# Eight tiles of gate weights ahead of the query weights, and two gate copies moved behind the fourth group of picks

## The chip, the cores and the metric

The kernel runs on all 8 cores of one Trainium2 chip. Each core computes 64 of the 512 positions; the cores do not exchange data. The metric is the device time of the slowest core, in microseconds (us), as the median of several runs. Engines are named as in the profile: PE is TensorE, PEld its weight load, DVE is VectorE, ACT is ScalarE, POOL is GpSimd, SP is SyncE, whose queue issues the plain DMAs.

## The reference

One layer of a streaming encoder, in float32, on x of 512 x 2048 with a conditioning vector c of 2048.

```python
cond = jax.nn.silu(c)
mod = cond @ w_ada[l] + b_ada[l]
shift1, scale1, gate1, shift2, scale2, gate2 = jnp.split(mod, N_MOD, axis=-1)
...
x = x + gate1[:, None, :] * (merged @ w_out[l])
h2 = modulate(rms_norm(x, norm2_g[l]), shift2, scale2)
x = x + gate2[:, None, :] * peer_ffn(h2, w_query[l], sub_keys[l], expert_down[l], expert_up[l])
```

`merged` is the gated sum of a chunked attention branch and a pooling branch. `peer_ffn` makes queries q = h2 @ w_query, scores them against two sets of 128 sub-keys for each of 8 heads, takes the best 16 of each and then the best 16 of their 256 sums. Each token thereby picks 128 of 16384 experts with softmax weights. For each pick the row of `expert_down` is dotted with h2, goes through Gelu and the weight, and scales the row of `expert_up`; the scaled rows are added.

## The kernel before

**The stream.** All dense weights lie in HBM as one list of 194 tiles of 128 x 2048 float32 (1 MB), in the order of the table `GROUPS` (line 56). SP's queue loads them one after the other into a ring of 12 slots (`RING`); the load of tile n waits until PE has used tile n - 12 (`tile_used`, line 297). PE's `product` (line 353) waits for a tile, does its four fp32 products of 512 columns into one PSUM bank (each shows as two matmul instructions in the profile, so a tile is eight) and counts `tile_used` up. Every engine's program is an order written out by hand, so `GROUPS` and the order of the `product` calls have to agree.

**The end of the stream.** Behind the output projection PE makes shift2 and scale2 (four groups of eight tiles), from which `mod_columns` makes columns; ACT and DVE then make h2 (lines 726 and 902), which the query products need. Then come `query_0` and `query_1` (tiles 162 to 177), and `gate2_0` and `gate2_1` (tiles 178 to 193). Between the tiles of `query_1` and `gate2_0` PE runs, in pieces, the transposes of the query rows (`query_columns`), the sub-key scores (`sub_scores`) and the transposes of h2 into `h2_rows` (line 613). ACT copies sums and scores out of PSUM (lines 735, 739, 741). DVE's `choose(0)` and `choose(1)` pick the experts of each half of the heads; the first lets POOL begin with the gathers of down rows.

**The gather stage.** Each core has 64 picks (two halves of the heads lie on the two halves of the 128 partitions). `GATHERS` (line 85) is POOL's fixed order: twelve down rows, then by turns four up rows and four down rows. Each gather fetches one row of 8 KB for each partition; rows whose weight is zero get a number out of bounds and are skipped. Down rows have 11 buffers: seven homes in memory that is free by then, and four slots of the ring; the down rows 7 to 10 wait for the use of tiles 182 to 185 (line 327). Up rows have the other eight slots and wait for tiles 186 to 193 (line 345). Before the first up row of each group of four POOL also waits for `ups_chosen`. DVE makes a dot product for each down row (line 999), after four of them ACT runs Gelu on them (line 759), DVE multiplies by the weights and makes the up row numbers (lines 986 to 991), ACT makes four diagonal matrices `diag` (line 765; three buffers of four), and PE adds the scaled up rows into banks 0 and 1 (line 624).

**The gate.** The sums of gate2 lie in banks 2 and 3, begun by `gate_bias` (line 370), four small matmuls. ACT copies them to `gate` (line 756), once `tile_used` has reached the end of each half. DVE waits for both copies only at the very end (line 1005), where it multiplies the gate with the sums and adds x.

```python
for g in range(2):
    act.wait_ge(tile_used, END[f"gate2_{g}"])
    act.activation(gate[:, g, :], bank[2 + g][:, :], ACT.Copy).then_inc(gate2_ready, 1)
for k in range(PICK_GROUPS):
    act.wait_ge(dots_done, PER * (k + 1))
```

Of the kernel before, what the change touches and what calls it, by code (L numbers as in the profile page):

```python
# [27 lines left out]
ACT = mybir.ActivationFunctionType  # L28
# [33 lines left out]
FIRST, END, COUNT = {}, {}, dict(GROUPS)  # L62
_n = 0
for _name, _tiles in GROUPS:
# [45 lines left out]
def build(nc, stream, vec_in, gate_in, x_rows, pool_w, keys_t, down, up, out):  # L110
    ctx = ExitStack()
    with ctx:
        def sem(name):
            return ctx.enter_context(nc.semaphore(name))
# [4 lines left out]
        def at(name, shape, off, dt=F32):  # L119
            size = 4  # L120
            for n in shape[1:]:
                size *= n
            assert BASE + off + size <= LIMIT, (name, off, size)
            return nc.alloc_sbuf_tensor_at(name, shape, dt, offset=BASE + off)
# [13 lines left out]
        gate = at("gate", [P, 2, BANK], o + 12 * KB)  # L138
# [61 lines left out]
        DIAGS = 3  # L200
# [7 lines left out]
        def v(name):  # L208
            return vec[:, VCOL[name]]
# [22 lines left out]
        bank = [*low_banks, *(h2_rows[:, b * BANK:(b + 1) * BANK] for b in range(4))]  # L232
# [12 lines left out]
        tile_used = sem("tile_used")  # L245
# [22 lines left out]
        gate1_ready, gate2_ready = sem("gate1_ready"), sem("gate2_ready")  # L268
# [22 lines left out]
        with nc.Block() as block:  # L291
# [60 lines left out]
            def _(pe):  # L352
                def product(name, b, lhs, t0=0, t1=None, opened=False):

                    count = COUNT[name]
                    for t in range(t0, count if t1 is None else t1):
                        n = FIRST[name] + t
                        pe.wait_ge(tile_landed[n % RING], 16 * (n // RING + 1))
                        w = slot[n % RING][:, :].rearrange("p (c h n) -> p c h n", c=2, h=2)
                        for c in range(2):  # L360
                            cc = 2 * t + c
                            for h in range(2):
                                mm = pe.matmul(bank[b][h * T:(h + 1) * T, :], lhs(cc), w[:, c, h, :],  # L363
                                               start=(cc == 0 and not opened), stop=(cc == 2 * count - 1))
                        mm.then_inc(tile_used, 1)
# [4 lines left out]
                def gate_bias(b, row):  # L370

                    for h in range(2):
                        r = row + h
                        pe.matmul(bank[b][h * T:(h + 1) * T, :],
                                  gate_rows[:, BANK + r * T:BANK + (r + 1) * T], gate_rows[:, 0:BANK],
                                  start=True, stop=False)
# [189 lines left out]
                mod_columns(1, 4)  # L566


                def h2_own(cc):
                    return h2_t[:, cc, 0:T]  # L570

                for cc in range(C):
                    pe.wait_ge(*((h2_odd, cc // 2 + 1) if cc % 2 else (h2_even, cc // 2 + 1)))
                    if cc % 2:
                        product("query_0", 0, h2_own, t0=cc // 2, t1=cc // 2 + 1)
# [3 lines left out]
                def query_columns(b):  # L579

                    pe.wait_ge(qr_copied, b + 1)
                    for j in range(4):
                        mm = pe.transpose(bank[4 + 2 * b][:, j * P:(j + 1) * P],
                                          q_rows[b][:, j * P:(j + 1) * P], ident)
                    mm.then_inc(qrt_done, 1)

                def sub_scores(b):

                    pe.wait_ge(qrt_copied, b + 1)
                    for j in range(4):  # L590
                        for h in range(2):
                            head = 4 * b + 2 * h + j // 2
                            mm = pe.matmul(bank[5 + 2 * b][h * T:(h + 1) * T, j * NK:(j + 1) * NK],
                                           qr_t[b][:, j, h * T:(h + 1) * T], keys[:, 2 * head + j % 2, :],
                                           start=True, stop=True)
                    mm.then_inc(sub_done, 1)

                product("query_1", 1, h2_own, t1=2)
                query_columns(0)
                product("query_1", 1, h2_own, t0=2, t1=4)  # L600
                pe.wait_ge(keys_landed, 16)
                sub_scores(0)
                product("query_1", 1, h2_own, t0=4)
                gate_bias(2, 4)
                product("gate2_0", 2, cond_lhs, t1=1, opened=True)
                query_columns(1)
                product("gate2_0", 2, cond_lhs, t0=1, t1=3, opened=True)
                sub_scores(1)
                product("gate2_0", 2, cond_lhs, t0=3, t1=5, opened=True)

                pe.wait_ge(sub_copied, 2)
                for cc in range(C):
                    mm = pe.transpose(h2_rows[:, cc * P:(cc + 1) * P], h2_t[:, cc, :], ident)
                mm.then_inc(h2r_done, 1)
                product("gate2_0", 2, cond_lhs, t0=5, opened=True)
                gate_bias(3, 6)
                product("gate2_1", 3, cond_lhs, opened=True)


                pe.wait_ge(qr_copied, 2)  # L620
# [20 lines left out]
            def _(act):  # L641
# [102 lines left out]
                def top_weights(b):  # L744
                    act.wait_ge(top_ready, b + 1)
                    w = weight[:, 2 * b:2 * b + 2, :]
                    act.activation(w, w, ACT.Exp).then_inc(top_exp, 1)
# [3 lines left out]
                top_weights(0)  # L751
                query_scores(1)
                top_weights(1)
                for g in range(2):
                    act.wait_ge(tile_used, END[f"gate2_{g}"])
                    act.activation(gate[:, g, :], bank[2 + g][:, :], ACT.Copy).then_inc(gate2_ready, 1)
                for k in range(PICK_GROUPS):
                    act.wait_ge(dots_done, PER * (k + 1))
                    act.activation(gelus[:, PER * k:PER * (k + 1)], dots[:, PER * k:PER * (k + 1)],  # L759
                                   ACT.Gelu).then_inc(gelu_done, 1)  # L760
                    act.wait_ge(acts_ready, k + 1)
                    if k >= DIAGS:
                        act.wait_ge(ups_done, PER * (k - DIAGS + 1))
                    for n in range(PER):
                        act.activation(diag[k % DIAGS][:, n, :], v("token"), ACT.Identity,  # L765
                                       scale=acts[:, PER * k + n:PER * k + n + 1]).then_inc(diag_ready, 1)

            @block.vector
            def _(dve):
# [332 lines left out]
```

## Time and profile before

| | |
|---|---|
| median of 3 runs | 865.99 us (865.36 to 866.68) |
| the profiled execution, its own time | 867.93 us |
| its span on the slowest core, core 7 | 866.1 us |
| spans of the cores | 851.0 to 866.1 us |
| median span of cores 0 to 3, of cores 4 to 7 | 852.0, 862.8 us |
| PE busy | 577.7 us (67%) |
| DVE, ACT, POOL busy | 218.5, 62.1, 128.0 us |
| DMA moved | 276.52 MB, mean 319 GB/s |

[...] A timeline row gives start, duration, engine, line, operation, output <- inputs, count, and in brackets how long the engine was idle before it and what ended the wait. In the rows of the chain of waits a piece of the chain has its start, its length and what it was.

### The profile page before, as it was taken

The numbers are of one execution on the slowest core, as the hardware profiler recorded it, in microseconds if no ns is written. First come the engines' busy times: TensorE is split into PE (matmuls) and PEld (weight loads), VectorE is DVE, ScalarE is ACT, GpSimd is POOL, SyncE is SP. The second block draws the span as 40 slices with busy tenths as digits, with TensorE's granted clock in tenths as the row PEclk, the third lists the DMA queues.
The fourth block names the chain that finished last, engine by engine and source line by source line (L and its number), as shares of the span: only waits on it lengthen the run. The fifth ranks groups of instructions, "written<-read, shape, count | busy, mean of one in ns | idle before, by whom it ended". The sixth has DMA issues, their size and how long they took to land.

```text
span 866.1 us, 5893 instructions; the slowest of 8 cores (851.0 to 866.1 us)
## 1 busy us (share of the span) xinstructions
PE 577.7 (67%) x2352; PEld 185.4 (21%) x2352; DVE 218.5 (25%) x393; ACT 62.1 (7%) x155; POOL 128.0 (15%) x132
## 2 busy tenths in 40 slices
PE   4866587977866667666665666676564564567767
PEld 1211142422311111121111112222111121122223
DVE  1000011030000010000100001079109856658881
ACT  0200020011000000010000001010001100001110
POOL 0000000000000000000000000013006745455731
PEclk9999999999999999999899999998767787698989
DMA  9999999999999999999999999999947999888962
GB/s 284 339 341 341 338 342 342 340 337 341 342 342 339 341 346 340 334 343 345 343 334 338 344 342 330 345 345 338 328 160 228 343 330 338 291 278 282 368 259 88
DMA packets 47419, 276.52 MB, mean 319 GB/s; under 512 B 13298, under 2 KB 13554, under 8 KB 13818
## 3 DMA queue, kind: packets, MB, share of 16 engines
q1 hardware_dynamic: 28960, 207.64, 70.5%
q0 software_dynamic: 18432, 68.51, 23.3%
q8 instruction: 18, 0.29, 0.1%
q14 instruction: 9, 0.07, 0.0%
HBM read 341.32 MB, written 0.52 MB: 395 GB/s over the span
## 4 chain that ended last, share of the span: by engine, by line
DMA 83%; PE 10%; issue 2%; POOL 1%; SPq 1%; another core or an unknown queue 1%; DVE 0%; ACT 0%; POOLq 0%; DVEq 0%
DMA slot<-stream 67%; DMA slot<-up,up_rows 10%; PE bank L624 5%; PE bank L363 4%; DMA home_last<-down,expert 3%; DMA home_mod<-down,expert 3%; PE bank L438 2%; SPq L298 1%; POOL slot L334 0%; POOL slot L346 0%; DVE x L1010 0%; DVE gate L1009 0%; ACT L759 0%; POOL home_keys L334 0%
## 5 line engine op out<-in xcount | busy, mean ns | idle before, releaser
L363 PE MATMUL bank<-slot,cond_rep 128*64 128x512 f32 x768 | 206.7, 667 | 120.3 <-DMA slot<-stream 120.2
L624 PE MATMUL bank<-slot,diag 128*64 128x512 f32 x512 | 137.0, 696 | 76.4 <-DMA slot<-up,up_rows 76.4
L363 PE MATMUL bank<-slot,h_t 128*64 128x512 f32 x448 | 106.3, 602 | 46.6 <-DMA slot<-stream 45.5
L363 PEld LDWEIGHTS bank<-slot,cond_rep 128*64 128x64 f32 x768 | 51.6, 147 | 267.3 <-DMA slot<-stream 180.4
L334 POOL DMA_INDIRECT home_xr<-down,expert x6 | 6.1, 1012 | 581.5 <-DVE expert L973 580.2
L624 PEld LDWEIGHTS bank<-slot,diag 128*64 128x64 f32 x512 | 46.5, 161 | 167.7 <-issue 163.9
L346 POOL DMA_INDIRECT slot<-up,up_rows x64 | 63.3, 988 | 109.5 <-PE bank L624 48.7
L363 PEld LDWEIGHTS bank<-slot,h_t 128*64 128x64 f32 x448 | 28.8, 136 | 119.4 <-DMA slot<-stream 66.6
L795 DVE TENSOR_TENSOR small<-h_rows,vec 128x8 f32<-128x8 f32 x8 | 1.0, 165 | 172.2 <-PE h_rows L382 172.2
L363 PE MATMUL bank<-slot,m_t 128*64 128x512 f32 x128 | 31.0, 605 | 17.7 <-DMA slot<-stream 17.7
L999 DVE CUSTOM_DVE_ANT_0 products_a<-slot,h_rows 128x2048 f32<-128x2048 f32 x11 | 25.1, 2286 | 16.4 <-DMA slot<-down,expert 16.4
L438 PE MATMUL bank<-slot,h_t 128*128 128x512 f32 x64 | 27.8, 594 | 1.1 <-DMA slot<-stream 1.1
L888 DVE TENSOR_TENSOR gate<-gate,bank 128x512 f32<-128x512 f32 x2 | 1.4, 688 | 97.6 <-PE bank L363 97.6
L999 DVE CUSTOM_DVE_ANT_0 products_b<-slot,h_rows 128x2048 f32<-128x2048 f32 x11 | 25.1, 2284 | 0.3 <-DMA slot<-down,expert 0.2
L334 POOL DMA_INDIRECT slot<-down,expert x22 | 21.8, 989 | 9.6 <-issue 4.6
L363 PE MATMUL bank<-slot,yp_t 128*64 128x512 f32 x64 | 15.5, 604 | 9.1 <-DMA slot<-stream 9.1
L363 PE MATMUL bank<-slot,y_t 128*64 128x512 f32 x64 | 15.5, 604 | 9.0 <-DMA slot<-stream 9.0
L873 DVE TENSOR_TENSOR merged<-ga,bank 128x512 f32<-128x512 f32 x2 | 1.4, 689 | 68.7 <-PE bank L363 68.7
L765 ACT ACTIVATE diag<-vec,acts 128x64 f32<-128x64 f32 x64 | 17.0, 336 | 3.8 <-DVE acts L986 3.8
L363 PEld LDWEIGHTS bank<-slot,m_t 128*64 128x64 f32 x128 | 7.9, 136 | 40.2 <-DMA slot<-stream 30.0
L657 ACT ACTIVATE mod_row<-bank 128x512 f32<-128x512 f32 x8 | 4.8, 601 | 157.6 <-PE bank L363 157.6
L438 PEld LDWEIGHTS bank<-slot,h_t 128*128 128x128 f32 x64 | 12.0, 190 | 17.0 <-issue 14.1
(174 smaller groups left out, 334.2 us busy)
## 6 DMA issues: line engine op xcount, KB each, us to landing
slot<-stream SPq DMA_DIRECT2D x194, 1024.0 KB, 33.8
xr<-x_rows SPq DMA_DIRECT2D x1, 1024.0 KB, 13.4
pool_wt<-pool_w SPq DMA_DIRECT2D x1, 1024.0 KB, 31.6
keys<-keys_t SPq DMA_DIRECT2D x1, 1024.0 KB, 34.0
slot<-up,up_rows POOLq DMA_INDIRECT x64, 17.3
vec<-vec_in SPq DMA_DIRECT2D x1, 488.5 KB, 3.4
slot<-down,expert POOLq DMA_INDIRECT x22, 26.0
out<-x SPq DMA_DIRECT2D x1, 256.0 KB, 2.1
```

What stands on the lines that cost most here:

```text
L298: sp.dma_start(slot[n % RING][:, :], stream[n]).then_inc(tile_landed[n % RING], 16)
L334: pool.indirect_dma_start(down_row[s][:, :], None, down, bass.IndirectOffsetOnAxis(ap=expert[:, column(n):column(n) + 1], axis=0), bounds_ ...
L346: pool.indirect_dma_start(up_row[s][:, :], None, up, bass.IndirectOffsetOnAxis(ap=up_rows[:, n:n + 1], axis=0), bounds_check=N_EXPERTS - 1 ...
L363: mm = pe.matmul(bank[b][h * T:(h + 1) * T, :], lhs(cc), w[:, c, h, :], start=(cc == 0 and not opened), stop=(cc == 2 * count - 1))
L438: mm = pe.matmul(bank[2 + h][:, :], h_t[:, cc, :], w[:, c, h, :], start=(cc == 0), stop=(cc == C - 1))
L624: mm = pe.matmul(bank[g][h * T:(h + 1) * T, :], diag[n // PER % DIAGS][:, n % PER, :], rows[:, h * BANK:(h + 1) * BANK], start=(n == 0), s ...
L657: act.activation(mod_row[k][:, g, :], bank[b0 + g][:, :], ACT.Copy).then_inc(rows_copied, 1)
L765: act.activation(diag[k % DIAGS][:, n, :], v("token"), ACT.Identity, scale=acts[:, PER * k + n:PER * k + n + 1]).then_inc(diag_ready, 1)
L795: ins = dve.tensor_tensor(dst[:, 8 * g:8 * g + 8].rearrange("p (h n) -> p n h", h=2), blocks(b0 + g, 4)[:, :, 0:P:T], bias[:, 8 * g:8 * g ...
L873: dve.tensor_tensor(merged_g(g), ga[:, g, :], bank[g][:, :], ALU.mult).then_inc(wba_read, 1)
L888: dve.tensor_tensor(gate[:, g, :], gate[:, g, :], bank[2 + g][:, :], ALU.mult).then_inc(out_read, 1)
L999: dve.tensor_tensor_reduce(products[n % 2][:, :], down_row[s][:, :], h2_rows[:, :], 1.0, 0.0, ALU.mult, ALU.add, accum_out=dots[:, n:n + 1 ...
```

## The change

Three edits. The stream's table puts gate2_0 ahead of query_0. PE's program does the bias and all eight tiles of gate2_0 right behind the last `mod_columns`, before it waits for h2; in the places where pieces of gate2_0 were run between the query transposes, scores and h2 transposes, it runs the pieces of gate2_1. The query tiles thereby become tiles 170 to 185; gate2_1 keeps 186 to 193. ACT copies both halves of the gate inside the loop over groups, behind the diagonals of group k = DIAGS = 3, instead of ahead of the loop.

```diff
-          ("query_0", 8), ("query_1", 8), ("gate2_0", 8), ("gate2_1", 8)]
+          ("gate2_0", 8), ("query_0", 8), ("query_1", 8), ("gate2_1", 8)]
@@ PE, behind mod_columns(1, 4)
+                gate_bias(2, 4)
+                product("gate2_0", 2, cond_lhs, opened=True)
+
                 def h2_own(cc):
@@ PE, behind the queries
                 product("query_1", 1, h2_own, t0=4)
-                gate_bias(2, 4)
-                product("gate2_0", 2, cond_lhs, t1=1, opened=True)
+                gate_bias(3, 6)
+                product("gate2_1", 3, cond_lhs, t1=1, opened=True)
                 query_columns(1)
-                product("gate2_0", 2, cond_lhs, t0=1, t1=3, opened=True)
+                product("gate2_1", 3, cond_lhs, t0=1, t1=3, opened=True)
                 sub_scores(1)
-                product("gate2_0", 2, cond_lhs, t0=3, t1=5, opened=True)
+                product("gate2_1", 3, cond_lhs, t0=3, t1=5, opened=True)
 
                 pe.wait_ge(sub_copied, 2)
                 for cc in range(C):
                     mm = pe.transpose(h2_rows[:, cc * P:(cc + 1) * P], h2_t[:, cc, :], ident)
                 mm.then_inc(h2r_done, 1)
-                product("gate2_0", 2, cond_lhs, t0=5, opened=True)
-                gate_bias(3, 6)
-                product("gate2_1", 3, cond_lhs, opened=True)
+                product("gate2_1", 3, cond_lhs, t0=5, opened=True)
@@ ACT
                 top_weights(1)
-                for g in range(2):
-                    act.wait_ge(tile_used, END[f"gate2_{g}"])
-                    act.activation(gate[:, g, :], bank[2 + g][:, :], ACT.Copy).then_inc(gate2_ready, 1)
                 for k in range(PICK_GROUPS):
...
                                        scale=acts[:, PER * k + n:PER * k + n + 1]).then_inc(diag_ready, 1)
+
+                    if k == DIAGS:
+                        for g in range(2):
+                            act.wait_ge(tile_used, END[f"gate2_{g}"])
+                            act.activation(gate[:, g, :], bank[2 + g][:, :], ACT.Copy).then_inc(gate2_ready, 1)
```

## Rows read from the trace of the kernel before

**Rows 1.** The page's 40 slices of 21.65 us: granted PE clock and DMA share, tenths.

```profile
PEclk9999999999999999999899999998767787698989
DMA  9999999999999999999999999999947999888962
```

**Rows 2.** Windows of core 7 around the stream's end and later.

```profile
580.00:600.00 20.00, 12.71 (x68) 5.54 (x64) 14.20 (x58) 0.83 (x2) 7.42 (x7) 0.91 1.00 343
600.00:610.00 10.00, 6.44 (x20) 1.36 (x20) 9.20 (x15) 0.60 (x1) 4.98 (x6) 0.83 0.99 336
610.00:620.00 10.00, 5.38 (x16) 1.26 (x16) 1.14 (x2) 0.00 (x0) 0.67 (x1) 0.83 1.00 333
620.00:630.00 10.00, 6.39 (x16) 1.53 (x16) 0.00 (x0) 0.00 (x0) 0.00 (x0) 0.59 0.98 322
630.00:640.00 10.00, 6.19 (x20) 1.25 (x16) 0.00 (x0) 0.00 (x0) 0.00 (x0) 0.73 0.64 247
640.00:650.00 10.00, 6.18 (x16) 1.25 (x16) 0.00 (x0) 1.58 (x2) 0.00 (x0) 0.66 0.07 30
650.00:660.00 10.00, 2.50 (x6) 0.85 (x8) 9.35 (x11) 1.56 (x6) 6.27 (x7) 0.62 0.56 157
...
720.00:740.00 20.00, 10.27 (x34) 3.36 (x36) 11.80 (x15) 1.47 (x6) 9.48 (x10) 0.67 0.95 343
```

**Rows 3.** Timeline of POOL on core 7: gathers of down rows, and the first up row.

```profile
580.62 1.13 POOL L334 DMA_INDIRECT home_xr<-down,expert  x1 [580.17 <-DVE expert L973]
...
596.14 2.05 POOL L334 DMA_INDIRECT home_h2t<-down,expert  x1 [10.61 <-PE h_rows L613]
...
609.68 0.99 POOL L334 DMA_INDIRECT home_xr<-down,expert  x1 [0.27 <-issue]
652.11 0.99 POOL L346 DMA_INDIRECT slot<-up,up_rows  x1 [41.44 <-DVE up_rows L991]
```

**Rows 4.** Timeline of DVE on core 7: the first and the fourth dot product.

```profile
601.57 2.29 DVE L999 CUSTOM_DVE_ANT_0 products_a<-home_xr,h_rows 128x2048 f32<-128x2048 f32 x1
...
608.84 2.29 DVE L999 CUSTOM_DVE_ANT_0 products_b<-home_last,h_rows 128x2048 f32<-128x2048 f32 x1 [0.56 <-DMA home_last<-down,expert]
```

**Rows 5.** Timeline of ACT on core 7: query copies, gate copy, Gelu's table, second Gelu.

```profile
550.03 0.60 ACT L735 ACTIVATE q_rows<-bank 128x512 f32<-128x512 f32 x1 [20.28 <-PE bank L363]
...
574.76 0.60 ACT L735 ACTIVATE q_rows<-bank 128x512 f32<-128x512 f32 x1 [11.32 <-PE bank L363]
...
607.67 0.60 ACT L756 ACTIVATE gate<-bank 128x512 f32<-128x512 f32 x1 [11.86 <-PE bank L363]
...
649.01 1.28 ACT L759 ACT_TABLE_LOAD   x1
...
660.22 0.21 ACT L759 ACTIVATE gelus<-dots 128x4 f32<-128x4 f32 x1 [8.41 <-DVE dots L999]
```

**Rows 6.** Timeline of PE on core 7: first query tiles, gate bias, last tile.

```profile
527.16 3.65 PE L363 MATMUL bank<-slot,h_t 128*64 128x512 f32 x16 [1.12 <-DVE h_t L902]
...
574.64 1.07 PE L374 MATMUL bank<-gate_rows 8*64 8x512 f32 x4
...
644.67 3.68 PE L363 MATMUL bank<-slot,cond_rep 128*64 128x512 f32 x8 [1.23 <-DMA slot<-stream]
```

**Rows 7.** Windows of core 7, 2 us each, in the hole.

```profile
638.00:640.00 2.00, 0.85 (x4) 0.00 (x0) 0.00 (x0) 0.00 (x0) 0.00 (x0) 1.00 0.35 148
...
642.00:644.00 2.00, 1.45 (x6) 0.00 (x1) 0.00 (x0) 0.00 (x0) 0.00 (x0) 0.55 0.11 45
644.00:646.00 2.00, 1.33 (x4) 0.53 (x6) 0.00 (x0) 0.00 (x0) 0.00 (x0) 0.50 0.01 4
...
652.00:654.00 2.00, 0.00 (x0) 0.00 (x0) 2.00 (x3) 0.00 (x0) 1.62 (x2) 0.61 0.10 16
```

**Rows 8.** The weighted sums: group on the page, and last long piece of the chain.

```profile
L624 PE MATMUL bank<-slot,diag 128*64 128x512 f32 x512 | 137.0, 696 | 76.4 <-DMA slot<-up,up_rows 76.4
...
839.23 21.67 PE bank L624 x92
```

## The prediction

> **What bounds the kernel now.** I read the 40 slices of the page first. DMA stands at 9 tenths in the first 29, then comes one slice of 4 and one of 7, then 9 and 8 almost to the end [rows 1]. So the kernel is a stream limited by DMA with one hole, and the windows locate it on core 7, the slowest core: busy share 0.98 to 1.00 up to 630 us, 0.64 in the next ten, 0.07 in the ten after, 0.56 in the ten after that, and 0.95 still in 720 to 740 [rows 2]. Idle DMA time there is 3.6 + 9.3 + 4.4 = 17.3 us. Before the hole nothing but more bandwidth could help; behind it the gathers need the DMA as badly as the stream did.
>
> Then I asked what opens the hole, engine by engine. GpSimd issues eight gathers of down rows from 596.14 to 609.68 (the first four went out from 580.62), and then nothing for 41.44 us: it waits for the row numbers of the first up rows [rows 3]. Those come from VectorE, whose first four dot products start at 601.57; the fourth starts at 608.84, after 0.56 us of waiting for its row, and takes 2.29 [rows 4]. They are done at 611.1, but the Gelu on them waits for 39 us more. In between ScalarE copies out the second gate's sums: the first half at 607.67, and the second half when TensorE has used the last stream tile; the table load for Gelu stands right behind at 649.01 [rows 5]. That last tile starts at 644.67 and takes 3.68 us [rows 6]. So the chain is: last gate2 tile, copy, Gelu, row numbers, up gathers. It is a wait by program order alone, as the Gelu needs nothing of the copy.
>
> One more thing has to be seen. The share does not fall at once: it is 0.11 in 642 to 644 and 0.01 after that, and rises again only in 652 to 654 [rows 7]. The 16 engines run out at different times between 630 and about 644.5.
>
> **The change, part by part.** The stream order puts eight tiles (gate2_0) ahead of the 16 query tiles. Bytes and issues are the same; SP's wait for tile n-12 keeps its form, the keys' DMA is issued earlier and does not move. So everything in front of the hole costs nothing in DMA time. TensorE's gate2_0 product with its four bias matmuls (1.07 us [rows 6]) moves to just before the query product. There TensorE waited 1.12 us for h2 [rows 6], which is now covered. I count that at nothing, since DMA paced the tiles; if the cover were gone it would be 1.1 us, no more.
>
> Query tiles come eight tiles later. Eight tiles without gathers beside them are the time between the two query copies, 574.76 - 550.03 = 24.7 us [rows 5]. All that hangs on the query moves by this:
> - first down gathers 580.62 + 24.7 = 605.3; the fifth, which waits for the transposes of h2, 596.14 + 24.7 = 620.8.
> - second choice done and first dot 601.57 + 24.7 = 626.3; fourth dot starts 633.5 and ends 635.8.
>
> The ScalarE copies move behind group k = 3. So Gelu no longer waits for gate2_1. From the start of its table load to the first up gather the trace shows 652.11 - 649.01 = 3.1 us [rows 3, 5]. First up gather: 635.8 + 3.1 = 638.9, against 652.1: **13.2 us earlier**. The copies cost 2 x 0.60 us of ScalarE between two Gelus [rows 5]; ScalarE waits 8.41 us for the dots there, so I put them at nothing, and 1.2 us if that wait were gone. DVE wants the gate only at the very end. GpSimd's queue has no instruction moved. Its waits on used tiles get easier: down rows 7 to 10 need tiles 182 to 185, now query tiles, and the first up row needs tile 186, the first of gate2_1, whose place in TensorE's order is the one that starts at 575.8 now (behind the bias matmuls [rows 6]), so about 600.5, 38 us before it is wanted. Up rows 4 to 7 need the last four tiles, which all engines have delivered by 644.5, see below; as TensorE then sits idle for the next rows, this costs 0 to 2 us of those four issues.
>
> Does the DMA stay fed until then? At 580.6 about fourteen tiles are still to come: the tile behind the bias matmuls at 574.64 [rows 6] is the first of sixteen, and at three us each (24.7 / 8) two are used by then. That is 14.7 MB at most. From 580.6 to 646 the DMA moved 6.65 + 3.36 + 3.33 + 3.22 + 2.47 + 0.30 = 19.3 MB [rows 2], so the 12 down gathers are about 4.7 MB. After the change 14.7 - 24.7 x 0.341 = 6.3 MB of stream are left at 605.3, or 0.39 MB for each engine, 18 us at 341/16 GB/s even for an engine without any gathered row: to 623.8, and the further gathers come at 620.8. So there is no new hole, and the same engines run out at the same times as before, from 630 to 644.5.
>
> The idle DMA time left is then what lies before 638.9, plus the start. From 630 to 640 3.6 us were idle [rows 2]; 0.7 of it lies behind 638.9 (1.1 us at a share of 0.35 [rows 7]), and an issue takes 1 to 2 us to bring data (652.11, share still 0.10 in 652 to 654 [rows 3, 7]), in which half of the engines are idle and half still work: 4.8 us in all. Regained: 17.3 - 4.8 = **12.5 us**.
>
> An engine that runs out last gains less: it stood idle only from 644.5 to 654, 9.5 us [rows 7]. [...] I take 12, near the share, because up to 740 all engines are busy nearly always again (0.95 in 720 to 740 [rows 2], slices of 9 before it [rows 1]), so no single one holds the others up and the lag is absorbed by the rows in flight.
>
> **Bounds.** At the most the whole hole is filled, 17.3. At the least the fourth down row lands last of all, at 644.5 instead of 633.5: then the first up gather goes out at 644.5 + 2.3 + 3.1 = 649.9 and the gain is 2.2. In the profiled execution, 867.9 us with a span of 866.1, I forecast 855.9. That execution lies 1.9 above the median of the runs, 866.0, so the median becomes **854.0**. The bounds are 848.7 and 863.8.
>
> **Rivals.**
> 1. The last DMA engine sets the pace. For: the 14 us over which the engines run out. Against: the full shares later. Gain 9.5 down to 5, about 856.5 to 861. [...] Chance 0.16, and 0.08 more for 861 to 864.
> 2. Nothing gained: the hole is shorter but the time is given back in the gathers. Between 740 and 800 the DMA share is not full (8 tenths in slices 35 to 37 [rows 1]), so something else already holds there, the time a gather takes to land, or TensorE. If that stretch set the end whatever comes before, the end stays at 866. Against it: every start in the gather stage comes earlier, and each event waits only for earlier ones. The same outcome would come if the copy were not what held Gelu, which the table load right behind the copy speaks against. Chance 0.05.
> 3. Slower: TensorE's clock. It is the one thing here whose speed may change. It falls in the gather stage: PEclk is 9 in 26 of the first 27 slices, then 6 to 9 [rows 1]. Before it fell TensorE's work came in regular short bursts; it fell as the gaps before a tile grew (the 512 matmuls of the sums have 76.4 us of waiting between them [rows 8]). [...] Chance 0.05.
>
> **How the numbers follow.** The forecast's own range, gains of 10.5 to 14, 852 to 855.5, has 0.55. Gains up to 17.3 have 0.11. A run of this kernel can tell some 0.2%, 1.7 us, from no change. Faster by more than that: 0.55 + 0.11 + 0.16 + 0.08 = 0.90; within it 0.05; slower 0.05. The range of 8 in 10 goes from 849.5 (almost the whole hole) to 861.0 (rival 1's end).
>
> **What would show it.** Right: copies out of the query at about 574.7 and 599.4; first down gather near 605.3, first dot near 626.3, first up gather near 639; the two gate copies behind the fourth Gelu, with ScalarE still waiting for dots before the fifth; DMA share in 640 to 650 above 0.7 instead of 0.07; about 5 us of idle DMA in the hole. Wrong: an up gather later than 645; a share below 0.9 between 605 and 630 (a new hole, since only eight tiles lie behind the query); a wait of GpSimd for used tiles before up rows 4 to 7; a gather stage, first up gather to end, that is more than 3 us longer than the 214.0 us of now (866.1 - 652.1); a granted clock clearly under the one of before in 660 to 760.

## The result and the profile after

The change makes the kernel faster: 854.87 us (median of 7 runs, 850.31 to 856.92) against 865.76 (8 runs, 864.72 to 867.45). The ratio is 0.9864, 95% interval 0.9843 to 0.9886, which is 11.8 us of 866 (9.9 to 13.6); the two medians alone are 10.9 apart. The forecast was 854.0, range 849.5 to 861.0. The profiled execution took 850.96 us, 3.9 under its median, with spans of 838.9 to 849.2; the slowest is core 6, so the rows below are core 6's unless they say core 7.

The page's slices (21.2 us each), granted clock and DMA share. The slices of 4 and 7 [rows 1] are gone:

```profile
PEclk9999999999999999999999999999965878697889
DMA  8999999999999999999999999999999989999952
```

The windows around the stream's end, columns as in [rows 2]: the stretch; then for PE, PEld, DVE, ACT and POOL the busy time and the count of instructions; the granted TensorE clock as a share of full speed; the mean busy share of the 16 DMA engines; and what they moved, in GB/s. The last row is core 5's:

```profile
610.00:620.00 10.00, 7.24 (x32) 2.98 (x32) 9.65 (x34) 1.51 (x2) 4.18 (x4) 0.83 0.99 338
620.00:630.00 10.00, 4.68 (x16) 0.99 (x16) 9.73 (x16) 0.00 (x0) 4.22 (x5) 0.82 1.01 343
630.00:640.00 10.00, 0.00 (x0) 0.00 (x0) 9.62 (x13) 1.27 (x5) 5.43 (x6) 0.50 0.97 302
640.00:650.00 10.00, 0.00 (x0) 0.00 (x0) 9.21 (x13) 1.27 (x5) 7.56 (x9) 0.50 1.00 336
650.00:660.00 10.00, 8.76 (x28) 2.98 (x30) 4.46 (x8) 1.27 (x5) 4.86 (x5) 0.64 0.99 338
720.00:740.00 20.00, 12.73 (x40) 4.15 (x42) 16.75 (x21) 1.88 (x8) 12.58 (x13) 0.72 0.94 317
...
620.00:630.00 10.00, 7.32 (x34) 2.69 (x34) 9.56 (x22) 1.51 (x2) 6.13 (x7) 0.83 0.64 211
```

Where the share was 0.64, 0.07 and 0.56 [rows 2] it is now 0.97, 1.00 and 0.99 (0.90, 0.99 and 0.99 on core 7, from which the rows of before are). But core 5 has a small new hole ahead of it, 0.64 in 620 to 630, which comes back below. From 600 to 680 us the DMA of core 7 was idle for 80 x (1 - 0.78) = 17.6 us before and 80 x (1 - 0.98) = 1.6 after. The mean of the eight cores, worked out the same way, fell from 15.5 to 2.5 us: 13.0 regained, near the 11.8 of the time. The shares are rounded to 0.01, which is 0.8 us of such a window.

GpSimd's gathers, as in [rows 3]. Down rows start later than before (602.29 against 580.62), the first up row much earlier (633.04 against 652.11; on core 7 it is 633.34):

```profile
602.29 1.13 POOL L334 DMA_INDIRECT home_xr<-down,expert  x1 [601.84 <-DVE expert L976]
...
625.38 0.99 POOL L334 DMA_INDIRECT home_xr<-down,expert  x1 [1.23 <-DVE dots L1002]
633.04 0.99 POOL L346 DMA_INDIRECT slot<-up,up_rows  x1 [6.68 <-DVE up_rows L994]
```

VectorE, as in [rows 4]. The fourth dot product starts at 628.92, when the third is read out, and did not wait for its row:

```profile
622.29 2.29 DVE L1002 CUSTOM_DVE_ANT_0 products_a<-home_xr,h_rows 128x2048 f32<-128x2048 f32 x1
...
628.92 0.08 DVE L1002 DVE_READ_ACCUMULATOR2_ANT dots<- 128x1 f32 x1
628.92 2.28 DVE L1002 CUSTOM_DVE_ANT_0 products_b<-home_last,h_rows 128x2048 f32<-128x2048 f32 x1
```

ScalarE, as in [rows 5]. Gelu's table is loaded while ScalarE still waits for the dots; the two gate copies stand in one row at 669.16, and the Gelu behind them waits 13.13 us for dots all the same:

```profile
571.46 0.60 ACT L736 ACTIVATE q_rows<-bank 128x512 f32<-128x512 f32 x1 [44.60 <-PE bank L363]
...
595.73 0.60 ACT L736 ACTIVATE q_rows<-bank 128x512 f32<-128x512 f32 x1 [10.61 <-PE bank L363]
...
616.54 1.28 ACT L757 ACT_TABLE_LOAD   x1
631.25 0.21 ACT L757 ACTIVATE gelus<-dots 128x4 f32<-128x4 f32 x1 [13.42 <-DVE dots L1002]
...
669.16 1.06 ACT L769 ACTIVATE gate<-bank 128x512 f32<-128x512 f32 x2
683.35 0.21 ACT L757 ACTIVATE gelus<-dots 128x4 f32<-128x4 f32 x1 [13.13 <-DVE dots L1002]
```

TensorE, as in [rows 6]. The bias and the early tiles follow the last columns at once. Behind the last tile, done at 628.2, TensorE waits 23.06 us for the first up rows; the last two rows are core 7's, where it waits 14.78 us:

```profile
523.08 1.07 PE L374 MATMUL bank<-gate_rows 8*64 8x512 f32 x4
...
625.43 2.75 PE L363 MATMUL bank<-slot,cond_rep 128*64 128x512 f32 x8 [1.98 <-DMA slot<-stream]
651.24 10.00 PE L625 MATMUL bank<-slot,diag 128*64 128x512 f32 x32 [23.06 <-DMA slot<-up,up_rows]
...
626.60 3.68 PE L363 MATMUL bank<-slot,cond_rep 128*64 128x512 f32 x8 [1.96 <-DMA slot<-stream]
645.06 9.31 PE L625 MATMUL bank<-slot,diag 128*64 128x512 f32 x32 [14.78 <-DMA slot<-up,up_rows]
```

The weighted sums, as in [rows 8]: waiting and busy time are nearly what they were, and the last long piece of the chain is the same kind of work.

```profile
L625 PE MATMUL bank<-slot,diag 128*64 128x512 f32 x512 | 141.7, 717 | 74.7 <-DMA slot<-up,up_rows 74.6
```

```profile
825.54 18.27 PE bank L625 x84
```

### The profile page after: what moved, and what is told of

Read it like the earlier page. It is cut to its first block, busy times and chain, and to the rows that moved or that the text cites. A ratio compares the mean times of both kernels' runs of the same rounds, so it can differ in the third digit from the quotient of the medians.

```text
span 849.2 us, 5893 instructions; the slowest of 8 cores (838.9 to 849.2 us)
## 1 busy us (share of the span) xinstructions
PE 567.7 (67%) x2352; PEld 180.4 (21%) x2352; DVE 219.1 (26%) x393; ACT 61.9 (7%) x155; POOL 127.7 (15%) x132
## 4 chain that ended last, share of the span: by engine, by line
DMA 78%; PE 11%; issue 4%; DVE 3%; POOL 2%; SPq 1%; ACT 0%; POOLq 0%; DVEq 0%
DMA slot<-stream 63%; DMA slot<-up,up_rows 10%; DMA slot<-down,expert 5%; PE bank L625 4%; PE bank L438 3%; PE bank L363 3%; SPq L298 1%; POOL slot L346 1%; DVE products_b L1002 1%; PE h_rows L501 0%; POOL slot L334 0%; DVE products_a L1002 0%; PE h_rows L460 0%; DVE x L1013 0%; DVE gate L1012 0%
## 5 line engine op out<-in xcount | busy, mean ns | idle before, releaser
L363 PE MATMUL bank<-slot,cond_rep 128*64 128x512 f32 x768 | 194.5, 631 | 113.3 <-DMA slot<-stream 113.2
L625 PE MATMUL bank<-slot,diag 128*64 128x512 f32 x512 | 141.7, 717 | 74.7 <-DMA slot<-up,up_rows 74.6
L363 PEld LDWEIGHTS bank<-slot,cond_rep 128*64 128x64 f32 x768 | 49.4, 141 | 251.1 <-DMA slot<-stream 170.0
L363 PE MATMUL bank<-slot,yp_t 128*64 128x512 f32 x64 | 15.5, 604 | 10.4 <-DMA slot<-stream 10.4
L363 PE MATMUL bank<-slot,y_t 128*64 128x512 f32 x64 | 15.5, 604 | 9.9 <-DMA slot<-stream 9.9
L916 DVE MAX8 val<-s_all 128x8 f32<-128x128 f32 x8 | 1.7, 280 | 64.0 <-ACT s_all L742 64.0
L757 ACT ACTIVATE gelus<-dots 128x4 f32<-128x4 f32 x16 | 3.3, 206 | 184.8 <-DVE dots L1002 184.8
```

Of the source, the lines that this page charges most:

```text
L625: mm = pe.matmul(bank[g][h * T:(h + 1) * T, :], diag[n // PER % DIAGS][:, n % PER, :], rows[:, h * BANK:(h + 1) * BANK], start=(n == 0), s ...
L916: ins = dve.max(val[:, j, 0:8], s[:, j, :])
```

## The experiments

Each kernel was timed beside the kernel before on the same chip. The kernel before had medians of 882.9, 872.0 and 868.8 us in the three batches, so between batches only ratios are compared; within one, times are. A time expected for a run is meant for a kernel before at 866 us. "Idle" is 80 x (1 - DMA share) in the window from 600 to 680 us of the profiled execution, mean of the eight cores, so with the rounding some tenths of a microsecond mean nothing; "first up" is the first up gather on core 7.

| kernel | tiles ahead | copies stand | first up, us | idle, us | ratio, 95% interval |
|---|---|---|---|---|---|
| before | 0 | ahead of the loop | 652.1 | 15.5 | 1 |
| the change | 8 | group 4 | 633.3 | 2.5 | 0.9864, 0.9843 to 0.9886 |
| change_again | 8 | group 4 | 645.9 | 5.5 | 0.9847, 0.9817 to 0.9878 |
| change_3 | 8 | group 4 | 633.1 | 2.8 | 0.9848, 0.9821 to 0.9875 |
| copies_only | 0 | group 4 | 620.0 | 3.3 | 0.9827, 0.9801 to 0.9853 |
| copies_only_2 | 0 | group 4 | 618.1 | 2.4 | 0.9811, 0.9785 to 0.9838 |
| four_ahead | 4 | group 4 | 625.8 | 1.7 | 0.9831, 0.9804 to 0.9857 |
| order_only | 8 | ahead of the loop | 645.9 | 5.3 | 0.9851, 0.9816 to 0.9886 |
| copies_first_group | 0 | group 1 | 615.5 | 6.8 | 0.9876, 0.9853 to 0.9899 |
| twelve_ahead | 12 | group 4 | 650.2 | 11.5 | 0.9943, 0.9928 to 0.9958 |
| both_ahead | 16 | group 4 | 661.7 | 24.5 | 1.0076, 1.0048 to 1.0104 |
| late_gelu_copies | 0 | group 4 | 635.6 | 2.9 | 0.9840, 0.9810 to 0.9870 |
| late_gelu_change | 8 | group 4 | 654.4 | 19.0 | 1.0018, 0.9997 to 1.0039 |
| busy_wait | 8 | group 4 | 634.7 | 3.5 | 0.9848, 0.9821 to 0.9875 |

### Each edit alone

**copies_only**: the stream order of before, and only this edit.

```diff
                 top_weights(1)
-                for g in range(2):
-                    act.wait_ge(tile_used, END[f"gate2_{g}"])
-                    act.activation(gate[:, g, :], bank[2 + g][:, :], ACT.Copy).then_inc(gate2_ready, 1)
...
+                    if k == DIAGS:
+                        for g in range(2):
+                            act.wait_ge(tile_used, END[f"gate2_{g}"])
+                            act.activation(gate[:, g, :], bank[2 + g][:, :], ACT.Copy).then_inc(gate2_ready, 1)
```

> Stream order of before; only ScalarE's two gate copies go behind the fourth group. My theory: the hole of 17.3 us was opened by the Gelu that stood behind the copy of the last tile's sums, so this edit alone closes it. First dots at 601.6 as before, Gelu at about 611.5, first up gather near 614 instead of 652, DMA share in 630 to 650 above 0.9, time 849 to 856. The rival, that the early tiles are what brings the gain, expects the up rows to be held by tiles that land late and 862 or more.

It took 867.13 us (6 runs) against 882.94, ratio 0.9827, which is 851 at 866. Its timeline of ScalarE and GpSimd on core 7:

```profile
601.24 1.28 ACT L756 ACT_TABLE_LOAD   x1
615.92 0.21 ACT L756 ACTIVATE gelus<-dots 128x4 f32<-128x4 f32 x1 [13.41 <-DVE dots L1001]
```

```profile
620.01 0.99 POOL L346 DMA_INDIRECT slot<-up,up_rows  x1 [5.16 <-PE bank L363]
625.47 0.98 POOL L346 DMA_INDIRECT slot<-up,up_rows  x1 [4.46 <-PE bank L363]
```

Gelu runs at 615.92, on the heels of the fourth dot. Up gathers now do wait for used tiles, 5.16 and 4.46 us, and the first comes 6 us later than expected. That costs little: the stream's last tiles keep the engines busy meanwhile, and the hole is closed (3.3 us idle).

**order_only**: the change with the two copies put back ahead of the loop.

```diff
+                for g in range(2):
+                    act.wait_ge(tile_used, END[f"gate2_{g}"])
+                    act.activation(gate[:, g, :], bank[2 + g][:, :], ACT.Copy).then_inc(gate2_ready, 1)
                 for k in range(PICK_GROUPS):
...
-                    if k == DIAGS:
-                        for g in range(2):
-                            act.wait_ge(tile_used, END[f"gate2_{g}"])
-                            act.activation(gate[:, g, :], bank[2 + g][:, :], ACT.Copy).then_inc(gate2_ready, 1)
```

> Stream order of the change; the two copies stay ahead of the loop over groups. My theory: with the eight tiles ahead the last tile is used near 630, when the fourth dot product ends near 631, so the copies no longer hold Gelu and cost at most 0.6 to 2 us: 855 to 857.5, first up gather 633 to 636. The rival, that moving the copies is what counts and the order only costs, expects a hole as before and 863 or more.

870.04 us, ratio 0.9851, the same as the change beside it (870.18). At 866 the ratio is 853.1, 2 us under what I expected: the copies cost nothing here. Its ScalarE on core 7:

```profile
637.48 0.60 ACT L757 ACTIVATE gate<-bank 128x512 f32<-128x512 f32 x1 [7.57 <-PE bank L363]
638.09 1.28 ACT L760 ACT_TABLE_LOAD   x1
644.13 0.20 ACT L760 ACTIVATE gelus<-dots 128x4 f32<-128x4 f32 x1 [4.76 <-DVE dots L1000]
```

The second copy runs at 637.48, six us before the dots are ready. The first up gather came at 645.9 instead of the 633 to 636 expected; in the change's own trace of that batch it came at 645.9 too, as that whole batch was slower (its second query copy stands at 606.67, that of the first profile of the change on core 7 at 595.72). So **either edit alone brings the whole gain, and together they bring it once.** One takes Gelu from behind the copy, the other makes the copy early: on core 7 the last tile starts on TensorE at 644.67 in the kernel before [rows 6] and at 626.60 in the change.

**change_again**: the change in the same batch.

> The change itself, for comparison on the same chip: 852 to 857, ratio 0.984 to 0.989 by every theory.

870.18 us, ratio 0.9847.

### How many tiles ahead

**both_ahead**, and later **four_ahead** and **twelve_ahead**, keep the copies in the fourth group and change how many gate2 tiles lie ahead of the query tiles.

```diff
-          ("gate2_0", 8), ("query_0", 8), ("query_1", 8), ("gate2_1", 8)]
+          ("gate2_0", 8), ("gate2_1", 8), ("query_0", 8), ("query_1", 8)]
@@ PE
                 product("gate2_0", 2, cond_lhs, opened=True)
+                gate_bias(3, 6)
+                product("gate2_1", 3, cond_lhs, opened=True)
...
```

> All sixteen gate2 tiles ahead of the query tiles, none behind. My theory: the choice of experts goes another 24.7 us later (first up gather near 657 instead of 633) while only about 5 MB of down rows are left to cover it, so a hole of some 20 us opens and the time is 868 to 882. The rival, that the order does not matter once the copies are out of Gelu's way, expects 852 to 858.

889.07 us, ratio 1.0076, slower than the kernel before (872.6 at 866) and 18.9 us slower than the change. Behind the queries PE's program then has no gate2 tiles left. Core 7's windows:

```profile
610.00:620.00 10.00, 7.73 (x48) 2.82 (x44) 1.56 (x10) 1.19 (x2) 0.00 (x0) 1.00 0.94 316
620.00:630.00 10.00, 6.47 (x28) 1.87 (x28) 9.69 (x46) 2.59 (x4) 0.00 (x0) 1.00 0.14 61
630.00:640.00 10.00, 4.86 (x32) 4.13 (x32) 9.55 (x44) 0.60 (x2) 3.63 (x4) 0.55 0.26 89
640.00:650.00 10.00, 0.00 (x0) 0.00 (x0) 9.55 (x29) 1.51 (x2) 8.11 (x8) 0.50 0.99 331
```

The stream is over at 620, and the DMA idles until the choice of experts is made: 0.14, then 0.26.

> Four gate2 tiles ahead of the query tiles, twelve behind; copies behind the fourth group. My theory, that only idle DMA time counts: the first up gather goes out about 12 us earlier than with eight tiles ahead, yet the DMA was idle for only some 2 to 5 us there, so the ratio to before is 0.981 to 0.986, as with none and with eight. The rival, that the time follows the first up gather, expects 12 us (0.014) less than the change: 0.971.

855.95 us against 871.95, ratio 0.9831. The first up gather is 7.5 us earlier than in the change, not the 12 expected, and the ratio is lower by 0.0016 to 0.0033, with overlapping intervals. If the time followed the gather, 7.5 us would be 0.0087.

> Twelve gate2 tiles ahead, four behind. My theory: between eight ahead (about 2 to 5 us of idle DMA) and sixteen (some 24) the hole opens by about 3 us for each tile once the cover is used up, so 10 to 15 us idle, 6 to 11 us more than the change, ratio 0.991 to 0.998. If the cover of down rows were larger than I think, it stays at 0.985; if any tile ahead cost its 3 us, it is already 0.999 or more.

866.39 us, ratio 0.9943, 11.5 us idle. So the early tiles cost little up to eight and then some 2 us each (0.9943 - 0.9848 = 0.0095, 8.2 us for four), and 2.9 us each for the last four (0.0133, 11.5 us). In the order of the kernel before sixteen tiles lay behind the queries as cover; four are not enough.

Eight are at the edge. In copies_only and four_ahead, with sixteen and twelve tiles behind the queries, the DMA share from 605 to 630 us is 0.99 or more on every core. With eight it is 0.80 on core 5 in the profile of the change, 0.78 to 0.85 on cores 1 to 3 in change_3, and in change_again core 7 has this:

```profile
620.00:630.00 10.00, 5.73 (x28) 2.82 (x30) 9.69 (x50) 0.82 (x2) 0.00 (x0) 0.83 0.78 279
```

So on some cores the stream does run out before the down gathers take over. In the first profile the slowest cores, 6 and 7, were not among them, and this hole (25 x 0.20 = 5.0 us on core 5) is much smaller than the one that was closed (17.6 us on core 7).

### Where the copies stand

**copies_first_group** is copies_only with the copies one group in.

```diff
-                    if k == DIAGS:
+                    if k == 0:
```

> Stream order of before, copies inside the loop but behind the first group instead of the fourth. The first Gelu is free, the second waits for the last tile (used at 650 to 661 in copies_only). My theory: the first four up rows and four more down rows are issued, some 3.3 MB or 10 us of DMA work, then GpSimd waits until past the last tile; a hole of about 3 to 10 us is left, ratio 0.985 to 0.994. The rival, that only the first group counts, expects the 0.983 of copies_only.

859.84 us, ratio 0.9876, 6.8 us idle, within what was expected. Its ScalarE on core 7:

```profile
614.98 0.57 ACT L768 ACTIVATE gate<-bank 128x512 f32<-128x512 f32 x1
648.97 0.60 ACT L768 ACTIVATE gate<-bank 128x512 f32<-128x512 f32 x1 [33.42 <-PE bank L363]
649.47 0.20 ACT L756 ACTIVATE gelus<-dots 128x4 f32<-128x4 f32 x1
```

The second Gelu stands behind the copy at 648.97 as the first did in the kernel before, but four up rows and four more down rows had been issued by then.

### The first up gather, or the idle DMA

In the prediction the sum was made twice: the first up gather 13.2 us earlier, and 12.5 us of idle DMA regained. The next two tell which of them the time follows. Both delay the first Gelu alone, by 24 copies into a buffer that nobody reads at that time; Gelu's table is then loaded behind them, 1.28 us more (at 632.46 on core 7 in late_gelu_copies, at 651.34 in late_gelu_change).

```diff
                     act.wait_ge(dots_done, PER * (k + 1))
+                    if k == 0:
+                        for n in range(24):
+                            act.activation(gate[:, 0, :], vec[:, 0:BANK], ACT.Copy).then_inc(late_step, 1)
+                            act.wait_ge(late_step, n + 1)
```

> copies_only with 24 copies of 512 columns (0.6 us each, some 15 us) put on ScalarE between the fourth dot product and the first Gelu; they write a buffer that nobody reads. First up gather near 637 instead of 622. My theory, that the gather counts only where the DMA would run dry: there the stream's last tiles still keep the engines busy until 630 to 645, so it costs 0 to 3 us. The rival, that the chain from the dots to the first up gather is what the end waits for, expects 13 to 15 us.

854.70 us against 852.41 of copies_only_2: 2.3 us, with overlapping intervals, for a first up gather that is 17.5 us later (635.6 against 618.1), idle 2.9 against 2.4. The last gather of that group moved less, by 8.4 us, as in copies_only_2 it had waited for a used tile. Core 7, first copies_only_2, then late_gelu_copies:

```profile
630.90 0.99 POOL L346 DMA_INDIRECT slot<-up,up_rows  x1 [3.28 <-PE bank L363]
...
639.32 0.99 POOL L347 DMA_INDIRECT slot<-up,up_rows  x1 [0.27 <-DVE dots L1006]
```

> The same delay in the change. First up gather near 649 to 660 instead of 633 to 646, behind the time at which the engines run dry (630 to 645). My theory: idle DMA of some 12 us more in the hole, so 9 to 14 us slower than the change, close to the kernel before. If the last DMA engine alone counted, it would be 5 to 10 us.

870.83 us against 855.60 of change_3: 15.2 us, a little over what I expected, with 16.2 us more of idle DMA (19.0 against 2.8). Here the whole group moved, by 21.3 us (654.4 against 633.1). Two windows of core 7:

```profile
620.00:640.00 20.00, 7.27 (x24) 1.53 (x20) 15.01 (x25) 4.55 (x8) 8.20 (x8) 0.78 0.92 311
640.00:660.00 20.00, 0.00 (x0) 0.00 (x0) 7.03 (x9) 13.33 (x24) 4.49 (x5) 0.50 0.22 72
```

The same 24 copies cost 2.3 us in one order and 15.2 in the other. The cost is near the added idle DMA time in both (0.5 and 16.2 us), and under the delay of the gathers in both: the chain from the dots to the up rows counts where the DMA has run dry.

> copies_only again, beside the change on one chip, to tell whether the early tiles are worth anything or cost something: by idle DMA (3.3 against 5.5 us in the earlier pair of traces) 0 to 3 us faster than the change, ratio to before 0.980 to 0.986.

852.41 us, ratio 0.9811.

> The change again, as the yardstick for the three others of this chip: ratio to before 0.984 to 0.988 by every theory.

855.60 us, ratio 0.9848. In both batches copies_only was 3 us under the change (867.13 to 870.18, 852.41 to 855.60), but the intervals of the ratios overlap each time. It has the lowest ratio measured here and is faster than the kernel before beyond doubt; that it beats the change is likely, as it has no new hole from 605 to 630, and not settled.

### TensorE's clock

**busy_wait** is the change with work for TensorE in its wait ahead of the first sums: 28 products, 56 matmul instructions in the profile, whose results are overwritten. In the change that wait is 14.78 us on core 7 and 23.06 on core 6, and on both the granted clock from 630 to 640 is 0.50.

```diff
                 pe.wait_ge(qr_copied, 2)
+                for n in range(28):
+                    pe.matmul(bank[n % 2][0:T, :], cond_rep[:, n % C, :], vec[:, 0:BANK], start=True, stop=True)
```

> [...] My theory: DMA sets the pace there, so neither the fuller clock nor the added work counts: same as the change within 0.3%. The rival, that the low clock at the start of the sums costs time, expects a gain of 0.3% or more; if the added work delays the first sums, a loss.

857.71 us, ratio 0.9848, the change's own. The same window of core 7, first in the change, then in busy_wait (the clock is the third number from the end):

```profile
640.00:650.00 10.00, 4.94 (x14) 1.78 (x16) 9.62 (x13) 1.27 (x5) 7.84 (x9) 0.52 0.99 331
```

```profile
640.00:650.00 10.00, 10.00 (x24) 3.15 (x23) 9.62 (x13) 1.28 (x5) 7.84 (x9) 1.00 1.00 334
```

In this stretch the granted clock went from 0.52 to 1.00, and the time stayed. But the run changed two things. The added products ran until 655 and held the first sums back:

```profile
654.73 0.64 PE L627 MATMUL bank<-slot,diag 128*64 128x512 f32 x1
```

That is 9.7 us later than in the change (645.06), and the busy time of all sums on core 7 is nearly the same, 136.1 against 138.6 us. So the run shows that a higher clock ahead of the sums together with a later first sum is worth nothing within 0.3%; it doesn't show what the clock alone would be worth in the rest of the gather stage.

## Why the prediction was right

**The cause** was right, and is shown: Gelu stood behind a copy that waited for the last tile. copies_only removes that and nothing else, and closes the hole.

**The sum** went by idle DMA, 17.3 on core 7 less 4.8 left. Measured: 17.6 and 1.6 there, 15.5 and 2.5 as the mean of the cores; 3.2 us less was left on core 7 than I had put. I took 12; the time fell by 11.8 by the ratio, 10.9 by the medians. That it came so near is in part luck. The steps below were off by several microseconds, and the profiled execution, for which I put 855.9, took 850.96: I had carried over that it lay 1.9 above the median, and this one lies 3.9 under its own.

**The first up gather** was forecast for 638.9 and came at 633.0 and 633.3. Three terms of that step were off. The query's shift of 24.7: on core 7 the last scale2 copy came at 522.00 where it had been at 524.30 before, and from it to the second query copy it was 73.7 us in place of 50.5 (to 574.76 [rows 5]), a shift of 23.3; with all up to there 2.3 us ahead, the copy moved by 21.0. The first row is of the kernel before:

```profile
524.30 0.60 ACT L657 ACTIVATE mod_row<-bank 128x512 f32<-128x512 f32 x1 [24.48 <-PE bank L363]
...
522.00 0.60 ACT L658 ACTIVATE mod_row<-bank 128x512 f32<-128x512 f32 x1 [25.53 <-PE bank L363]
...
595.72 0.60 ACT L736 ACTIVATE q_rows<-bank 128x512 f32<-128x512 f32 x1 [11.01 <-PE bank L363]
```

The fourth row's wait: none (628.92 follows the third dot at once), where I had carried 0.6 us and its landing time over. And the 3.1 us from table load to gather: with ScalarE idle the table was loaded at 616.54, ahead of the wait, and from the last dot's end at 631.2 to the gather it was 1.8. I had taken the load into the chain as it stood in the trace of before, where it was behind the copy only because ScalarE came from there. Together they are some 5.5 us, nearly the whole miss.

**That the same engines run out at the same times, from 630 on,** did not happen: the up gathers at 633 reached them while nearly all were busy (0.97 in 630 to 640 on core 6, 0.90 on core 7). The stream itself ended earlier than I had assumed, its last tile starting on TensorE at 626.60 on core 7 in place of 644.67 [rows 6].

**"No new hole"** held on cores 6 and 7 and failed on core 5, where the share was 0.64 in 620 to 630. A share below 0.9 between 605 and 630 was one of my signs of being wrong, and the rows I had worked from were those of the slowest core only. In the first profile the other signs stayed away on cores 6 and 7: the gather stage took 213.9 us on core 7 and 216.2 on core 6, against 214.0, and the granted clock from 720 to 740 was 0.72, not under the 0.67 of before [rows 2].

**As a term of the time, the 13.2 us of the chain was the wrong thing to weigh.** It happened to lie near the 12.5. The pair of profiles can't tell the two apart: on core 7 the first up gather came 18.8 us earlier, 16.0 us of idle DMA were regained, and the span fell by 18.9. The later runs can: late_gelu_copies and four_ahead move the first up gather by 17.5 and 7.5 us with 1 to 3 us of effect.

**Nothing for the later queries**: right for eight tiles within the noise, and only just, as core 5 and the 3 us of copies_only say; with twelve it costs 8.2 us. The check of the cover (6.3 MB of stream at the first down gather) was the step that carried this.

**The tile waits of up rows 4 to 7**, 0 to 2 us: there were none in the change. **The copies at nothing**: right; Gelu waits 13.13 us behind them. order_only shows it from the other side.

**Rival 1**, the last DMA engine, with a gain of 5 to 9.5: the measured gain lies above, 9.9 to 13.6, and late_gelu_change cost 15.2 where the lag of the last engine would have cost 5 to 10. But the traces leave room for it. That a gathered row is held back by its last engine was this rival's assumption, and no run shows it. From the issue of the first up gather to the first sum on its row it is 11.7 us on core 7 in the change (633.34 to 645.06) and 18.2 on core 6, against 5.4 in the kernel before (652.11 [rows 3] to the row here):

```profile
657.50 5.34 PE L624 MATMUL bank<-slot,diag 128*64 128x512 f32 x12 [9.14 <-DMA slot<-up,up_rows]
```

A wait for the last engine would look like this, and so would a mere queue behind the down rows; no run tells them apart. That the time still went by the mean share I put down to the other rows in flight, which is not shown by itself.

**Rival 2**, nothing gained: fell. **Rival 3**, the clock: it forecast a slower kernel, and fell with the result and the granted clocks above; busy_wait bears only on the stretch ahead of the sums. That other speeds stay put was assumed and held for what was looked at: in the kernel before, on core 7, the 64 dot products took 2.27 to 2.29 us each and the 64 copies into `diag` 0.33 to 0.35, while TensorE's granted clock lay between 0.66 (667 to 677 us) and 0.98 (677 to 687); a tile's eight matmuls took 1.94 us at 572.78, where it was full, and 3.68 at 644.67, where it was down to 0.50.

## What to carry to other kernels

Where the DMA is the bound, look for the stretch in which it runs dry and count only that; how early an engine gets somewhere was worth little here while the DMA had work (17.5 us of the first up gather for 2.3 us of the time). ScalarE's first Gelu waited 39 us (611.1 to 650.3) behind a copy of which it needed nothing, so a copy whose result is wanted only at the end should not stand ahead of work that feeds the DMA; moving it (ratio 0.9827), or making its input early (0.9851), are two ways to the same gain, and they didn't add up (0.9847 beside both). When weights are moved ahead of a decision that starts gathers, keep enough of the stream behind it: here twelve tiles covered the choice of experts on all cores (a share of 0.99 or more from 605 to 630 us), eight on some (0.80 on core 5), and four did not (11.5 us idle). And look at every core: the slowest one can be free of a hole that others have.

## What was not expected of the hardware

In the profile of change_again four cores had a clearly lower mean granted clock than the other four, and their spans were much the same (medians of cores 0 to 3 and 4 to 7):

```profile
die 0 (median of its cores): 863.6 us, clock 0.799
die 1 (median of its cores): 862.8 us, clock 0.913
```

And the load of ScalarE's table did not belong to the wait of the instruction it served: it ran 14.7 us ahead of its Gelu (616.54 to 631.25), once the engine had nothing before it.
